# Gates by one Silu, ScalarE's tables loaded at the head of a stage, and every first-unit weight group stored in bfloat16

## What was changed

Gates: before, ScalarE wrote tanh(P/2) to one of two ring buffers and VectorE formed (tanh + 1) * P, twice the silu, with the factor of two taken out by halved constants elsewhere. Now one Silu activation reads the bank and writes `yT`; the constants are whole, and the ring buffers serve the token shift alone.

Tables: before, the loads were placed automatically, each directly ahead of the activation that lacks its set. Now the program asks for functions at the head of its stages, ahead of the stage's waits; a first dry pass finds the longest stretches that one set covers, and a load is written at the first request of each stretch.

Weights: all 13 groups of the first unit are stored in bfloat16 from the buffer; Q, C, GD, VD and U of layer 0 leave the list of casts, and the remaining 21 casts stand at new places.

```diff
+class Tables:
+    SETS = {"exp_and_others": ("exp", "tanh"), "natural_log_exp_and_others": ("ln", "exp"), "gelu_and_others": ("gelu", "tanh"),
+            "silu_and_others": ("silu", "tanh")}
...
+    def need(self, e, *funcs):
+        for f in funcs:
+            if self.n in self.loads:
+                e.preload_act_table_set(self.loads[self.n])
+            if not self.loads:
+                self.asked.append(f)
+            self.n += 1
+
+    def settle(self):
+        at, live = 0, list(self.SETS)
+        for k, f in enumerate(self.asked):
+            left = [s for s in live if f in self.SETS[s]]
+            if not left:
+                self.loads[at] = live[0]
+                at, left = k, [s for s in self.SETS if f in self.SETS[s]]
+            live = left
+        self.loads[at] = live[0]
+        self.n = 0
...
-    if is_shift(_u, _g, _c) or _g in GATES:
+    if is_shift(_u, _g, _c):
         RING[_u, _g, _c] = len(RINGC)
...
-    STORED = ("X", "A0", "A1", "A2", "A3", "GA", "GB", "GC")
-    LATER = [(0, "O%d" % m) for m in range(4)] + [(0, g) for g in ("Q", "C", "GD", "VD", "U")] + [lg for lg in casts if lg[0]]
+    STORED = [g for g, _ in GIN]
+    LATER = [(0, "O%d" % m) for m in range(4)] + [lg for lg in casts if lg[0]]
...
@@ act_ck
-        if is_shift(u, g, c) or g in GATES:
+        if g in GATES:
+            tables.need(e, "silu")
+        if g in ("VD", "U"):
+            tables.need(e, "gelu")
+        if is_shift(u, g, c):
             pr = ring_prev(u, g, c)
...
         elif g in GATES:
-            e.activation(out=ringbuf(u, g, c)[:, 0:tn], in_=P[:, 0:tn], func=AF.Tanh, scale=0.5).then_inc(*a_ck.hit(key))
+            e.activation(out=yT[:, GATES[g] + c, 0:tn], in_=P[:, 0:tn], func=AF.Silu).then_inc(*a_ck.hit(key, free))
...
@@ act_lo
+        tables.need(e, "tanh")
@@ act_pp
         if k == 0:
+            tables.need(e, "tanh")
...
         elif k == 2:
+            tables.need(e, "exp")
+            tables.need(e, "ln")
             q.wait_ge(g_pre, ("end",) + ps_)
             q.wait_ge(v_pre, ("cs", u, p))
@@ dve_ck
-        elif g in GATES:
-            q.wait_ge(a_ck, key)
-            e.scalar_tensor_tensor(out=yT[:, GATES[g] + c, 0:tn], in0=ringbuf(u, g, c)[:, 0:tn], scalar=1.0, in1=P[:, 0:tn], op0=ALU.add, op1=ALU.mult)\
-                .then_inc(*v_ck.hit(key, free))
...
-    CAST_IN = [(0, "C"), (0, "GD"), (0, "U"), (1, "A1"), (0, "O0"), (0, "O1"), (0, "O2"), (0, "O3"), (1, "GA")]
-    CAST_IN += [(1, "GB"), (1, "GC"), (1, "Q"), (1, "C"), (1, "GD"), (3, "X"), (3, "A1"), (3, "A3"), (1, "O1"), (1, "O3"), (3, "GA")]
-    CAST_IN += [(3, "GC"), (3, "C"), (3, "VD"), (4, "X"), (4, "A1"), (4, "A3")]
+    CAST_IN = [(0, "U"), (1, "X"), (1, "A1"), (1, "A3"), (0, "O1"), (0, "O3"), (1, "GA"), (1, "GC"), (1, "C")]
+    CAST_IN += [(1, "VD"), (3, "X"), (3, "A1"), (3, "A3"), (1, "O1"), (1, "O3"), (3, "GA")]
+    CAST_IN += [(3, "GC"), (3, "C"), (3, "VD"), (4, "X"), (4, "A2")]
...
-        e.scalar_tensor_tensor(out=yT[:, 12 + g, 0:tn], in0=stmp[:, 0:tn], scalar=0.5, in1=yT[:, 12 + g, 0:tn], op0=ALU.mult, op1=ALU.mult).then_inc(*v_sg.hit(("y", u, g)))
+        e.tensor_tensor(out=yT[:, 12 + g, 0:tn], in0=stmp[:, 0:tn], in1=yT[:, 12 + g, 0:tn], op=ALU.mult).then_inc(*v_sg.hit(("y", u, g)))
```

More of the change, by code:

```diff
@@ L89 @@
 _o = 0
-for _n, _w in [("ident", 128), ("eye2", 64), ("mask", 512), ("b1", 128), ("b64", 128), ("bh", 128), ("rm", 512), ("ui", 128), ("E", 2048)]:
+for _n, _w in [("ident", 128), ("eye2", 64), ("mask", 512), ("b1", 128), ("b64", 128), ("rm", 512), ("ui", 128), ("E", 2048)]:
     CB[_n] = (_o, _o + _w)
@@ L110, in make_consts @@
     cb[:, slice(*CB["b64"])] = same / 64.0
-    cb[:, slice(*CB["bh"])] = same * 0.5
     rm = np.ones(512)
@@ L196, in wait_ge, with __init__ @@
             self.past[sig.name] = n
+class Tables:
+    SETS = {"exp_and_others": ("exp", "tanh"), "natural_log_exp_and_others": ("ln", "exp"), "gelu_and_others": ("gelu", "tanh"),
+            "silu_and_others": ("silu", "tanh")}
+    def __init__(self):
+        self.asked = []
+        self.loads = {}
+        self.n = 0
[15 more added lines that the diff above has]
+        self.loads[at] = live[0]
+        self.n = 0
 class Dry:
@@ L848, in pe_gn @@
             P = take(q, it)
-            e.matmul(P[:, 0:tn], lhsT=C_("bh"), rhs=rkp[:, p, 0:tn], start=True, stop=True).then_inc(*p_gn.hit(("b", u, p)))
+            e.matmul(P[:, 0:tn], lhsT=C_("b1"), rhs=rkp[:, p, 0:tn], start=True, stop=True).then_inc(*p_gn.hit(("b", u, p)))
     def pe_as(q, e, it):
@@ L1102, in dve_prog @@
         for l in range(NW):
-            for off, n, m_, a_ in ((OMU, 13, -1.0, 1.0), (W0, 8, 0.5, 0.0), (NKK, 4, -32768.0, 0.0), (KA, 4, 0.5, 0.0), (KB, 4, -0.5, 1.0),
-                                   (LNW, 12, 0.5, 0.0)):
-                e.tensor_scalar(out=pc(l, off, n), in0=pc(l, off, n), scalar1=m_, scalar2=a_, op0=ALU.mult, op1=ALU.add).then_inc(*v_set.hit((l, off)))
+            for off, n, m_, a_ in ((OMU, 13, -1.0, 1.0), (W0, 8, 0.5, 0.0), (NKK, 4, -32768.0, 0.0), (KA, 4, 0.5, 0.0), (KB, 4, -0.5, 1.0)):
+                e.tensor_scalar(out=pc(l, off, n), in0=pc(l, off, n), scalar1=m_, scalar2=a_, op0=ALU.mult, op1=ALU.add).then_inc(*v_set.hit((l, off), "all"))
         q.wait_ge(a_set, "es")
-        e.tensor_scalar(out=es[:, :], in0=es[:, :], scalar1=2.0, scalar2=None, op0=ALU.mult).then_inc(*v_set.hit("es2", "all"))
         q.wait_ge(v_set, "all")
@@ L1306, in dve_gn @@
             q.wait_ge(g_gn, (u, p))
-            q.wait_ge(v_ck, (u, "GA", p))
+            q.wait_ge(a_ck, (u, "GA", p))
             e.scalar_tensor_tensor(out=yT[:, p, 0:tn], in0=yc[:, p % 2, 0:tn], scalar=pc(l, LNB + p), in1=yT[:, p, 0:tn], op0=ALU.add, op1=ALU.mult).then_inc(*v_gn.hit(("y", u, p)))
@@ L1335, in dve_ao @@
         q.wait_ge(p_att, ("t", u, i))
-        q.wait_ge(v_ck, (u, "GB", 3))
+        q.wait_ge(a_ck, (u, "GB", 3))
         e.tensor_tensor(out=yT[:, 4:8, sl], in0=tiles(common(it)[:, :].bitcast(BF16)[:, 0:512], 4), in1=yT[:, 4:8, sl], op=ALU.mult)\
@@ L1358, in dve_pm @@
         q.wait_ge(p_pl, (u, g))
-        q.wait_ge(v_ck, (u, "GC", g))
+        q.wait_ge(a_ck, (u, "GC", g))
         tn = tok(u)
@@ L1448, in pool_prog @@
         for l in range(L):
-            e.memset(va[:, l, 1 - l:5, :, 64:65].rearrange("p a x i -> p (a x) i"), 2.0).then_inc(*g_set.hit(("ones", l)))
+            e.memset(va[:, l, 1 - l:5, :, 64:65].rearrange("p a x i -> p (a x) i"), 1.0).then_inc(*g_set.hit(("ones", l)))
         e.memset(eb[:], 1.0).then_inc(*g_set.hit("eb"))
@@ L1635, in pool_sg @@
         q.wait_ge(a_ck, (u, "U", g))
-        q.wait_ge(v_ck, (u, "GD", g))
+        q.wait_ge(a_ck, (u, "GD", g))
         tn = tok(u)
@@ L1780, in build @@
     RHS = [(it[1], it[2]) for it in SCHED if it[0] == "rh"]
+    tables = Tables()
     progs = [pe_prog, act_prog, dve_prog, pool_prog, sp_prog]
@@ L1783, in build @@
         prog(Queue(Dry()))
+    tables.settle()
     for s in SIGS:
```

## What the kernel has to compute

```python
def hybrid_layer(x, ...):                     # two layers; d_model 2048, 4 x 2048 tokens
    h = rms_norm(x, pre_w)
    proj = h @ w_in                           # 2048 x 6016
    za, zb, zc, zd, gate = jnp.split(proj, SPLITS, axis=-1)
    ya = rwkv7_mixer(token_shift(za, mu), ...)
    yb = swa_sink_attention(zb, sinks)
    yc = pool_mixer(zc, pool_w, pool_scale)
    yd = spatial_gating(zd, sgu_norm_w, sgu_w, sgu_b)     # gelu, layer norm, u * (W_s v + b)
    y = jnp.concatenate([ya, yb, yc, yd], axis=-1) * jax.nn.silu(gate)
    return x + rms_norm(y @ w_out, post_w)

# in rwkv7_mixer
    w_log = -jax.nn.softplus(-(w0 + jnp.tanh(wd) @ w_up)) - 0.5
    decay = jnp.exp(-jnp.exp(w_log))
    a = jax.nn.sigmoid(a0 + ad @ a_up)
    kk = kk / jnp.maximum(jnp.sqrt(jnp.sum(kk * kk, axis=-1, keepdims=True)), 1e-12)
    # delta-rule state over the tokens, then a group norm per head of 64
```

## Baseline

| | |
|---|---|
| time, median of 3 runs | 2374.6 us (2364.11 to 2424.82) |
| profiled execution, slowest core | span 2362.3 us; the cores lie between 2314.6 and 2362.3 us |
| granted TensorE clock, mean of this core | 0.916 |
| TensorE busy | 1874.8 us (79%) |
| VectorE busy | 1137.7 us (48%) |
| ScalarE busy | 980.8 us (42%) |
| DMA queues' share of 16 engines | 32.4% hardware queue, 28.4% software (casting) queue |
| the chain that ended last | PE 47%, DMA 16%, ACT 12%, issue 12%, DVE 9% |

### Profiler output for the unedited kernel

How to read it: one execution, slowest core, us unless ns; L and a number is a source line. 1 busy time by engine, 2 the same in 40 slices (tenths; PEclk the granted TensorE clock), 3 DMA queues, 4 the chain that set the end, 5 groups by cost and what they waited for, 6 DMA issues and landing times.

```text
span 2362.3 us, 55814 instructions; the slowest of 8 cores (2314.6 to 2362.3 us)
## 1 busy us (share of the span) xinstructions
PE 1874.8 (79%) x22012; PEld 983.5 (42%) x22012; DVE 1137.7 (48%) x1944; ACT 980.8 (42%) x1669; POOL 457.2 (19%) x753
## 2 busy tenths in 40 slices
PE   3778797777688779767885798798778678789988
PEld 2335443343333335324542354355445466345433
DVE  2345554344155444354644555556554445455453
ACT  3453354222155622433446534444543344543351
POOL 1210223000022110120223201212321321220230
PEclk9999899888899899988997999899889889999999
DMA  8886966988874776776458433542444972362244
GB/s 212 188 185 162 132 152 170 138 174 166 209 212 161 178 162 167 186 173 195 146 145 173 149 143 113 159 168 74 164 169 154 285 248 113 125 232 100 108 167 177
DMA packets 46177, 391.85 MB, mean 166 GB/s; under 512 B 5408, under 2 KB 6048, under 8 KB 21792
## 3 DMA queue, kind: packets, MB, share of 16 engines
q1 hardware_dynamic: 33248, 256.55, 32.4%
q0 software_dynamic: 12672, 131.73, 28.4%
HBM read 424.57 MB, written 97.52 MB: 221 GB/s over the span
## 4 chain that ended last, share of the span: by engine, by line
PE 47%; DMA 16%; ACT 12%; issue 12%; DVE 9%; POOL 2%; DVEq 0%; another core or an unknown queue 0%; ACTq 0%; SPq 0%; POOLq 0%
PE dense L705 22%; PE dense L700 10%; PE solve L728 7%; PE comm L728 3%; PE dense L702 2%; DMA sb_wbuf<-wsc_three 2%; DMA sb_pw<-post_norm_w 2%; DMA sb_xt<-x_scratch_a,sb_rows 2%; DMA sb_xt<-x 2%; DMA sb_xr<-x 2%; DMA sb_wbuf<-w_in_p 1%; ACT L1044 1%; DVE sb_tp L1228 1%; DMA sb_rk<-x 1%; ACT sb_xn L943 1%
## 5 line engine op out<-in xcount | busy, mean ns | idle before, releaser
L705 PE MATMUL dense<-sb_hT,sb_wbuf 128*128 128x512 bf16 (+3 forms) x4608 | 1041.7, 378 | 150.0 <-DVE sb_yT L1206 39.1
L705 PEld LDWEIGHTS dense<-sb_hT,sb_wbuf 128*128 128x128 bf16 x4608 | 443.1, 103 | 606.0 <-issue 261.3
L700 PE MATMUL dense<-sb_wbuf,sb_yT 128*128 128x512 bf16 x1408 | 345.0, 396 | 28.1 <-DVE sb_rk L1202 9.3
L700 PEld LDWEIGHTS dense<-sb_wbuf,sb_yT 128*128 128x128 bf16 x1408 | 132.0, 101 | 186.5 <-issue 54.4
L1265 DVE TENSOR_TENSOR sb_TT<-solve,sb_TT 128x512 bf16<-128x512 f32 x160 | 109.8, 686 | 161.5 <-PE solve L728 161.4
L1253 DVE TENSOR_TENSOR sb_PR<-solve,sb_cb 128x512 bf16<-128x512 f32 x256 | 163.7, 681 | 25.4 <-PE solve L728 24.1
L728 PE MATMUL solve<-sb_PR 64*64 64x64 bf16 x4608 | 107.7, 196 | 74.3 <-issue 53.9
L1055 ACT CAST sb_PR<-solve 128x512 bf16<-128x512 f32 x128 | 75.1, 586 | 209.4 <-PE solve L728 202.3
L1010 ACT ACTIVATE dense<-dense 128x512 f32<-128x512 f32 x88 | 51.3, 583 | 261.6 <-DVE sb_hT L1212 261.6
L1588 POOL TENSOR_TENSOR sb_Hf<-sb_hs,sb_sC 128x256 f32<-128x256 f32 x64 | 44.3, 692 | 584.7 <-DVE sb_hs L1281 584.7
L1206 DVE SCALAR_TENSOR_TENSOR sb_yT<-sb_shb,dense 128x512 bf16<-128x512 f32 (+1 forms) x96 | 61.3, 641 | 168.1 <-ACT sb_shb L981 168.0
(11 more groups left out here) (210 smaller groups left out, 2955.7 us busy)
## 6 DMA issues: line engine op xcount, KB each, us to landing
sb_wbuf<-wsc_four SPq DMA_DIRECT2D x33, 2048.0 KB, 11.0
sb_wbuf<-wsc_three SPq DMA_DIRECT2D x35, 1536.0 KB, 8.2
sb_wbuf<-wsc_out SPq DMA_DIRECT2D x20, 2048.0 KB, 9.0
wsc_four<-w_in_p POOLq DMA_DIRECT2D x13, 2048.0 KB, 22.5
sb_wbuf<-w_in_p POOLq DMA_DIRECT2D x8, 2048.0 KB, 19.5
wsc_out<-w_out_p POOLq DMA_DIRECT2D x8, 2048.0 KB, 23.9
sb_xt<-x SPq DMA_DIRECT2D x9, 1024.0 KB, 7.9
sb_wbuf<-w_in_p POOLq DMA_DIRECT2D x5, 1536.0 KB, 15.2
```

What stands on the lines that cost most here:

```text
L700: mm = e.matmul(P[:, :], lhsT=yT[:, k, c * 128:(c + 1) * 128], rhs=wt[:, k, :], start=s_, stop=t_)
L705: mm = e.matmul(P[:, 0:m], lhsT=wt[:, k, c * 128:(c + 1) * 128], rhs=hh[:, k, tn - m:tn], start=s_, stop=t_)
```

## Timing with the edit

Run time went down by 3.5%.

The changed kernel takes 2281.18 us (median; 2278.54 to 2311.2) against 2374.6 us: the ratio is 0.965, interval 0.9617 to 0.9684, or 83 us saved. Some executions show the cores of a die at a lower granted clock (in one execution of the gates alone 0.80 to 0.81 on one die, 0.92 to 0.93 on the other), or take over 1.5% more than the fastest; ratios, intervals and the gains worked out from them leave these out, so that 83 us is less than the distance of the two medians. The prediction was 2334 us, between 2297 and 2370.

What follows compares the result with a forecast made beforehand. The prediction took TensorE, busy 79% of the span, as the bound and priced only its waits: gates 24, loads 18, further switches -10, weights 12, sum 44 us, 41 after the clock, so 2334 us, between 2297 and 2370.

Steps and rivals of the forecast that it cites:

- The loads: ScalarE's table loads in the decay preparation: moved ahead of waits for VectorE's scan and the low-rank product, 18 us gained.
- the chain's 1%: Decay preparation: 33 loads ahead of the Ln, between two dependent activations, hold 1% of the span, about 24 us.
- the forecast one: Decay preparation: the Ln's loads run at the stage's head, where ScalarE waits for VectorE's scan anyway.
- The weights: First-unit weights: five layer-0 groups copied from their buffer, no longer read twice as float32; 12 us gained.
- The counter-entry: Against the weights' gain: later casts start later and sit close before their readers; no separate size, net 12 us.
- The gates: 96 gate chunks: VectorE's step and hand-over vanish, part of TensorE's 39.1 us wait returns under ScalarE; 24 us gained.
- the exposed loads: Attention's exponentials and GD chunks: Silu shares no set with Exp; about 20 more loads, 26 us, 10 reaching TensorE.
- The rival: ScalarE at gate banks: 60 more switches each hold TensorE 1.3 us, 78 us, about 2452 us; slower by over 2%: 0.04.
- The discount on top: Whole sum: a little of the 44 us goes back to the clock, granted at 0.92, leaving 41 us.

Runs made afterwards that it cites:

- `g_alone`: The kernel before with only the gates changed to one Silu, table loads still placed automatically, weights as before: 2340.32 us, ratio 0.9917.
- `w_store`: The kernel before with all thirteen first-unit groups stored from the buffer, five layer-0 casts left out, 21 others unmoved: 2345.37 us, ratio 0.9941.

## Afterwards

### Why the prediction was wrong: right direction, half of the gain

**The main cause of the 83 us.** Three changes, each of which pays by itself, and their gains add. The largest by its median is the placing of ScalarE's table loads: moved from between dependent instructions to ahead of the stages' waits, at the same number of loads, they gave 38 us alone (ratio 0.9841, interval 0.9774 to 0.9908). The weights alone gave 30 us (0.9874, 0.9825 to 0.9923), the Silu gates alone 20 us (0.9917, 0.9891 to 0.9942). The intervals overlap, so the order of the three is less sure than that each counts. The product of the three ratios is 0.964; the whole change measured 0.965. Gates and placing together, with the weights as before, gave about 57 us in two executions, where their parts make 57. The profiled execution of the whole change is no good witness of the sum: its slowest core took 2309.6 us, 28 us over the kernel's median time.

**The loads: the step that failed most.** The prediction gave 18 us to the loads: it took the chain's 1% on the 33 loads ahead of the Ln for 24 us, lowered that because not every preparation would hold TensorE, and gave no amount of its own to any other load. Moving the Ln's load alone gave 23 us (0.9901, 0.9866 to 0.9936). Moving all others and leaving this one gave 12 us (0.9951, 0.9924 to 0.9978). So 38 us stood where 18 were counted. That the 24 us read come so near to the 23 measured is luck: the page's 1% is rounded, and the chain of the slowest core before holds 24 of these loads, 30.8 us (30.8 to 35.9 over the cores). Of those some three quarters came back by the median, which is the share that the prediction kept. All loads together hold 69.4 us of that chain, and the 38.6 us of the others were left out of the sum. The mechanism was the forecast one: ScalarE's wait for VectorE's scan fell from 71.4 to 40.1 us with only the Ln's load moved, and stayed at 75.1 us without it; the load runs in time in which ScalarE waits anyway.

A single load takes the 1283 ns that every row here shows, and no further delay shows behind it: in the kernel before, the next instruction on ScalarE starts at most 0.02 us after the end of each of the 121 loads (core 2). In the preparation read before the change the whole switch cost 1.41 us from one activation's start to the next (1.94 us with the load between them, 0.53 us without).

**The weights: a mis-sized term.** The prediction saw that five float32 reads vanish and took 12 us, a fraction of a 47 us transfer of the post-norm weight on the chain; the weights alone measured 30 us. The place was right: VectorE waited 11.6 to 19.3 us for that transfer, by core, before, and at most 2.3 us with the weights alone. But the same traffic held more than this one transfer: between 425 and 480 us on core 2 DMA was 99% busy and TensorE worked 35.5 of 55 us. With the five casts gone and every other cast left in its place DMA was 35% busy and TensorE worked 53.3 us, and the time from the first chunk of output group O1 to that of O2 fell from 47.5 to 20.9 us. The counter-entry was also another than thought. The text feared the later casts; what cost was the new store of the first unit's last group, 39.5 us beside two casts, which held the next load's buffer: the chunk that needed it came about 25 us later than before. The gain is what is left of both. How the 30 us divide is in part open: five casts fewer alone gave 14 us (0.9941, 0.9913 to 0.9968), and whether the new places of the other casts give the rest is not shown, since the two intervals overlap.

**The gates: right, a little low.** Counted were 24 us less 10 for the exposed loads, 14 us; the gates alone measured 20 us, with an interval of 14 to 26. The VectorE step that went had taken 0.641 us on average, 61.3 us over its 96 chunks. The forecast of about 20 more loads was met by 23 (144 against 121): every passage between an exponential and a Silu had a load, 42 with the gates alone, where 12 of the same passages had one before. How much of these loads reached TensorE, the 10 us of the sum, no run measured by itself. Part of the wait did come back under ScalarE's name: of 39.1 us behind VectorE's gate instruction, 26.8 us stood behind ScalarE's with the gates alone, and 15.4 us in the full change, where the switches to Silu also run ahead of the wait.

**The rival**, a slower kernel by 60 more switches of set that each hold TensorE, did not come: there were 23 more, and even with the loads placed automatically, directly ahead of their activations, the gates gained.

**The discount on top.** Each of the three terms was set lower for what TensorE might not feel, and the sum once more, by 3 us, for the clock. The mean granted clock of the cores was 0.915 to 0.927 in the profiled execution before and 0.917 to 0.931 after: it took nothing back.

### What to carry to other kernels

Read a table load by what it stands behind, and not only by how many there are: the same 121 loads ahead of the waits beat 121 behind them by 38 us, and with the gates by Silu 23 more loads still went with a gain. Where the page shows a small share of the chain, take it from the trace before you price it: 1% here was 30.8 us, and all loads of the chain were 69.4 us. Look at traffic by stretch: a casting queue at 28% of the DMA engines over the span says little, a stretch at 99% DMA with TensorE at 64% says where a removed transfer pays (without five casts O1 to O2 took 20.9 us there instead of 47.5). When a buffer is to be stored before it is reused, its last store stands ahead of the next load (39.5 us here, on core 0); to keep casts away from it is the next thing to try, and was not tried here.

### What the runs showed of the hardware

- In the two preparations read, a switch of ScalarE's function set cost 1.41 us between two activations, 1.283 of them the load; the next activation started 0.02 us after the load's end, and at most that after each of the kernel's 121 loads (core 2).
- Between an exponential and a Silu a load stood in 42 of 42 places (`g_alone`, core 5); between an exponential and the tanh of the gates in 12 of the same 42 (before, core 2).
- 121 loads, 155.2 us in all, moved ahead of the waits, had only 3.2 us of idle time ahead of them, and ScalarE's wait for VectorE's scan fell from 71.4 to 38.4 us: loads ran in time that was waiting before.
- The 2 MB store from the weight buffer, a median of 16.3 us over the eight of the changed kernel (core 0), took 39.5 us where two casting transfers from DRAM to DRAM were issued within 17 us of its start (28.6 to 41.7 us over the cores). With one such transfer fewer there (`w_store`) it took 22.9 to 27.9 us.
